# The fourth sum of weight quarters in the MLP's down units: from an adding transfer to VectorE

### What does this kernel compute?

```
D_MODEL, SEQ, DEPTH, D_FF = 2048, 256, 2, 8192
def squared_relu_mlp(x, w1, w2):
    return jnp.square(jax.nn.relu(x @ w1)) @ w2
def reference(x, ...):
    h = x
    for i in range(DEPTH):
        y = diff_attention(h, ...) if i % 2 == 0 else gla(h, ...)
        h = layer_norm(DN_ALPHA * h + y, ln_g[i, 0], ln_b[i, 0])
        f = squared_relu_mlp(h, mlp_w1[i], mlp_w2[i])
        h = layer_norm(DN_ALPHA * h + f, ln_g[i, 1], ln_b[i, 1])
    return h
```

### Which lines change?

VectorE gets a third weight sum in each unit, right behind `down_lo` of product 3: it adds slot d (W10, as it was loaded for product 3) into slot a. GpSimd's adding transfer for the same sum is left out, and ScalarE's `hi` of product 6 waits for VectorE's count. The load that overwrites slot d, the next unit's first quarter, gets a wait for this sum. The count `t_summed` now grows by three in a unit.

```
--- before.py
+++ after.py
@@ -450,6 +449,7 @@
                     sp.wait_ge(lo_ready, at + P_AT[3] + 1)
+                    sp.wait_ge(t_summed, 3 * (FGS * m + i) + 3)
                     load_down(m, i + 1, first_slot(i + 1), 0, 0)
@@ -498,12 +498,9 @@
-                    pool.wait_ge(t_summed, 2 * u + 1)
+                    pool.wait_ge(t_summed, 3 * u + 1)
                     pool.dma_start(raw[:, 1], w_2[m][:, t:t + KPT, c + COLS:c + 2 * COLS], accum_op=ALU.add
                                    ).then_inc(t3_added, 16)
-                    pool.wait_ge(lo_ready, 4 * (G_MLP[m] + 2 + FG * i) + P_AT[2] + 1)
-                    pool.dma_start(raw[:, first_slot(i)], w_2[m][:, t:t + KPT, c:c + COLS], accum_op=ALU.add
-                                   ).then_inc(t4_added, 16)
@@ -1348,11 +1345,11 @@
                 elif p in (1, 2):
-                    act.wait_ge(t_summed, 2 * u + p)
+                    act.wait_ge(t_summed, 3 * u + p)
                 elif p == 4:
                     act.wait_ge(t3_added, 16 * u + 16)
                 else:
-                    act.wait_ge(t4_added, 16 * u + 16)
+                    act.wait_ge(t_summed, 3 * u + 3)
@@ -1954,10 +1951,10 @@
             def t_sum(m, i, c, j):
                 f = i + (G_MLP[m] + 2 - AHEAD_MLP[m])
-                a = first_slot(c)
-                dve.wait_ge(raw_full[j], 16 * f + 16)
+                a, b = first_slot(c), j if j < 3 else first_slot(c + 1)
+                dve.wait_ge(raw_full[b], 16 * f + 16)
                 dve.wait_ge(lo_ready, 4 * (FG * i + (G_MLP[m] + 2)) + P_AT[j - 1] + 1)
-                dve.tensor_tensor(raw[:, a], raw[:, a], raw[:, j], ALU.add).then_inc(t_summed, 1)
+                dve.tensor_tensor(raw[:, a], raw[:, a], raw[:, b], ALU.add).then_inc(t_summed, 1)
@@ -2044,6 +2041,7 @@
                 down_lo(m, i, c, 2)
                 down_lo(m, i, c, 3)
+                t_sum(m, i, c, 3)
                 up_lo(m, i, 3)
                 form_lo_of(S3, formed)
                 form_sum(S4, formed)
```

More of the change, by code:

```diff
@@ L282, in build @@
         t3_added = sem("t3_added")
-        t4_added = sem("t4_added")
         relu_done = sem("relu_done")
```

### What does the profiler show before the change?

One profiled execution on the slowest core, in us unless ns is written; L12 is line 12 of the kernel. 1 busy time (PEld: TensorE's weight loads), 2 busy tenths in 40 slices (PEclk: granted clock), 3 DMA queues, 4 the chain that ended last, 5 costly groups with the idle time before them and its releaser, 6 DMA issues.

```text
span 2126.6 us, 27191 instructions
## 1 busy us (share of the span) xinstructions
PE 2114.9 (99%) x10970; PEld 1815.3 (85%) x10970; DVE 1693.5 (80%) x1443; ACT 1172.9 (55%) x1043; POOL 183.9 (9%) x151
## 2 busy tenths in 40 slices
PE   9999999999999999999999999999999999999998
PEld 8888888988888888888898888889888888888886
DVE  5555549978988988989777445598888989989887
ACT  5443445556656656655564444445656666666562
POOL 3000000300000000000030111102000000000000
PEclk9999999999999999999999999999999999999999
DMA  9545546578989879887746544665789889888884
GB/s 308 177 139 199 174 159 227 195 230 259 259 233 291 241 230 290 243 252 221 265 152 229 179 158 158 233 221 205 213 251 262 254 237 261 251 262 256 228 254 153
DMA packets 237532, 478.91 MB, mean 225 GB/s; under 512 B 7728, under 2 KB 7728, under 8 KB 236400
## 3 DMA queue, kind: packets, MB, share of 16 engines
q1 hardware_dynamic: 204928, 406.61, 54.1%
q0 software_dynamic: 32064, 70.00, 17.9%
q10 hardware_dynamic: 432, 0.79, 0.1%
HBM read 475.27 MB, written 2.10 MB: 224 GB/s over the span
## 4 chain that ended last, share of the span: by engine, by line
PE 98%; DVE 1%; ACT 0%; DMA 0%; issue 0%; POOL 0%; ACTq 0%
PE ps L614 66%; PE ps L940 8%; PE ps L938 8%; PE ps L944 8%; PE ps L818 2%; PE ps L880 1%; PE ps L875 1%; PE ps L873 1%; PE ps L685 1%; DMA res<-in_x_dram 0%; DVE res L1736 0%; ACT hi L1155 0%; DVE ln_stats L1710 0%; PE ps L1119 0%; PE ps L783 0%; DVE res L1585 0%
## 5 line engine op out<-in xcount | busy, mean ns | idle before, releaser
L614 PE MATMUL ps<-X,hi 128*128 128x512 f32 (+1 forms) x3008 | 697.5, 377 | 1.9 <-ACT work L1474 1.2
L614 PEld LDWEIGHTS ps<-X,hi 128*128 128x128 f32 x3008 | 549.3, 188 | 102.1 <-ACT work L1474 1.4
L1357 ACT ACTIVATE hi<-raw 128x2048 fp32r<-128x2048 f32 x196 | 372.6, 1915 | 232.5 <-DVE raw L1960 150.7
L1946 DVE TENSOR_TENSOR lo<-raw,hi 128x2048 fp32r<-128x2048 f32 x196 | 444.5, 2285 | 20.4 <-PE ps L944 11.2
L1565 DVE TENSOR_TENSOR lo<-raw,hi 128x2048 fp32r<-128x2048 f32 x136 | 314.1, 2323 | 143.8 <-ACT hi L1155 142.2
L1155 ACT ACTIVATE hi<-raw 128x2048 fp32r<-128x2048 f32 x151 | 287.4, 1915 | 198.3 <-PE ps L614 158.9
L614 PE MATMUL ps<-X,lo 128*128 128x256 f32 x2816 | 387.0, 283 | 0.0
L614 PEld LDWEIGHTS ps<-X,lo 128*128 128x128 f32 x2816 | 373.2, 191 | 12.8
L1946 DVE TENSOR_TENSOR lo<-up_raw,hi 128x2048 fp32r<-128x2048 f32 x112 | 255.8, 2284 | 32.3 <-PE ps L614 32.3
L614 PE MATMUL ps<-hi,X 128*128 128x512 f32 x768 | 245.0, 394 | 0.0
L1341 ACT ACTIVATE hi<-up_raw 128x2048 fp32r<-128x2048 f32 x112 | 214.3, 1913 | 25.4 <-PE ps L944 11.2
(11 more groups left out here) (240 smaller groups left out, 2364.6 us busy)
## 6 DMA issues: line engine op xcount, KB each, us to landing
raw<-in_mlp_w_dram SPq DMA_DIRECT2D x144, 1024.0 KB, 8.2
up_raw<-in_mlp_w_dram SPq DMA_DIRECT2D x112, 1024.0 KB, 7.8
raw<-in_mlp_w_dram POOLq DMA_DIRECT2D x56, 1024.0 KB, 9.6
raw<-in_gla_w_in_dram SPq DMA_DIRECT2D x48, 1024.0 KB, 5.2
raw<-in_attn_w_qkv_dram SPq DMA_DIRECT2D x47, 1024.0 KB, 5.2
raw<-in_attn_w_o_dram SPq DMA_DIRECT2D x16, 1024.0 KB, 6.3
raw<-in_gla_w_o_dram SPq DMA_DIRECT2D x16, 1024.0 KB, 5.3
work<-in_ln_g_dram POOLq DMA_DIRECT2D x4, 1024.0 KB, 6.6
```

The lines of the kernel that those rows point to most:

```text
L614: return pe.matmul(o, w, m, start=start, stop=stop)
L1357: act.activation(hi[:, P_AT[p] % 4], raw[:, slot], ACT.Copy).then_inc(hi_ready, 2 if p == PRODUCTS - 1 else 1)
L1946: dve.tensor_tensor(lo[:, at % 3], src, hi[:, at % 4].bitcast(F32), ALU.subtract).then_inc(lo_ready, n)
```

### How long did it take before?

| what | value |
|---|---|
| time, median of 3 runs | 2128.31 us (2127.29 to 2128.35) |
| the profiled execution | 2128.34 us, span of its instructions 2126.6 us |
| TensorE's mean granted clock | 0.999 of full speed |
| TensorE busy | 2114.9 us, 99% of the span |
| VectorE busy | 1693.5 us, 80% |
| ScalarE, GpSimd busy | 1172.9 us (55%), 183.9 us (9%) |
| moved from and to HBM | 478.91 MB, mean 225 GB/s |

### Faster or slower?

Slower: a run takes 0.63% more time than it did.

The changed kernel takes 2141.86 us (median of 4 runs, 2140.55 to 2141.99) where the kernel before took 2128.33 (4 runs, 2127.29 to 2128.45): 1.0063 times as long, with a 95% interval of 1.0046 to 1.0081, 13.5 us slower.

What follows compares the result with a forecast made beforehand. TensorE's matmuls were taken to bound the kernel; stalls before product 4, 11 x 0.92 + 3 x 1.19 = 13.7 us, added to 2128.3 gave 2142.0 us, forecast case 2139 to 2146 (0.65), range 2136 to 2150 (0.8).

Steps and rivals of the forecast that it cites:

- TensorE is the limit, and the transfer returns nothing: In the MLPs, TensorE's matmuls set unit length; removing the transfer returns below 0.4 us, taken as 0.
- The delay of 2.20 us and the room of 1.28: Even units: the sum delays product 2's read-out 2.20 us against 1.28 us room; TensorE stands 0.92 us before product 4.
- Three units at 1.19 us: First unit of each MLP and last even unit: less room, so a stall of 1.19 us each before product 4.
- Odd units stall nobody, and tie VectorE to TensorE again: Odd units: VectorE's idle gaps swallow sum and carried delay; the second gap has 1.6 us left, units stay 41.3 us.
- 0.36 us left at product 6: Even units: product 6's low load keeps 0.36 us of room after VectorE's `lo`, so no second stall.
- The delay isn't hidden: Even units, against the rival that shorter VectorE rows without the transfer hide the delay: no change, 2126 to 2132 us, chance 0.07.
- SyncE's added wait: Load of the next unit's first quarter waits for the sum, about 2.2 us later; 1.4 us cover, costed at nothing.

Runs made afterwards that it cites:

- the partial sums: Changed kernel, but the fourth sum adds only two or three of the quarter's four row blocks: 2127.78 us with two, 2132.82 us with three.
- the last one: Changed kernel, but in even units product 2's read-out stands earlier and product 3's later: 2127.78 us, 1.0002 of the kernel before.

### Why was the prediction right?

The forecast was 2142.0 us; 2141.86 were measured, and the mechanism is the one foreseen. That the two agree to 0.14 us is partly luck, since executions of the changed kernel differ by 1.4 us. The fair comparison is the loss alone: 13.7 us were forecast, and the stretch lost 13.48.

*TensorE is the limit, and the transfer returns nothing.* Shown by the kernel without the sum: 0.03 us in the stretch, less than can be told, for a bound of 0.4.

*The delay of 2.20 us and the room of 1.28.* Shown from both sides by the partial sums, with the corner between 1.14 and 1.67 us. Product 4's load in the unit shown stood at 555.36 before and stands at 557.75; of these 2.39 us, 0.28 come from the start of the program (445.03 for 444.75), 1.19 from the first unit's stall (474.22 for 472.75, less the 0.28), and 0.92 are its own. The row lists 0.85 us of idle time ahead of that load, a little less than the lateness. What counts is the growth of the unit, 0.92 by the windows.

*Three units at 1.19 us.* This is the one term that was mis-sized: there were two, the first units of the MLPs. The last even unit got the usual 0.9. In the kernel before it had been 0.3 us nearer to its limit in that execution, and I read this as a property of the unit. It isn't one: the profile of the kernel without the sum has it again, that with the sum in odd units alone has not, and why is open. The sum by the right count is 12 x 0.92 + 2 x 1.19 = 13.4 us, where 13.48 were measured.

*Odd units stall nobody, and tie VectorE to TensorE again.* Shown by the run with the sum in odd units alone, and by the window of 41.30 us. The gap left ahead of add p3 is 2.12 us, for the at least 1.6 that I had by bounds.

*0.36 us left at product 6, the step that I trusted least.* 0.43 less the way to TensorE, on the trace. Once the stall at product 4 is taken away this place does become the next limit, as the kernel with one read-out moved shows.

*The delay isn't hidden.* One rival wanted VectorE to be held up by GpSimd's issue of the transfer. The `lo` of products 2 and 3 took 4.49 us beside that issue (542.72 in the earlier trace rows) and take 4.49 without it (544.19 above), so there was nothing to win back. This tests the issue of a transfer, and says nothing of GpSimd instructions that read SBUF themselves, with which the prediction compared it.

*SyncE's added wait costs nothing.* It is in all kernels with the full sum, also in the last one, which is as fast as before.

### What carries over to other kernels?

Work that is moved to an engine with idle time costs nothing only if that time lies ahead of the rows that are waited for: follow the engine's list from the place of insertion to the next idle gap, and hold each row's new end against its reader. If one row is late, look for what can be moved behind or ahead of it before giving up the change. Bytes that nobody waits for are worth nothing: here 29 MB, 6% of the traffic, gave back no time.

### What did the runs show of the hardware that I had not expected?

At the program's very end TensorE does a few float32 matmuls after pauses of its weight loads of 1.83 and 1.73 us. In the profiled execution of before its granted clock there is 0.50, the lower of its two levels (1.2 GHz); in that of the changed kernel, after the same pauses, it is 1.00:

```profile
2120.00:2122.00 2.00, 2.00 (x4) 0.87 (x3) 0.94 (x2) 0.00 (x0) 0.00 (x0) 0.50 0.37 139
```
```profile
2133.70:2135.70 2.00, 1.63 (x4) 0.38 (x2) 1.90 (x4) 0.00 (x0) 0.00 (x0) 1.00 0.45 167
```

From the first to the last of the last four weight loads it is 2.53 us in the first and 1.28 in the second, so this part of the program is 1.25 us longer or shorter by the level. The start of the first MLP also varies, from 443.71 to 445.37 us over the kernels here, whose lists ahead of it are the same. What share each has in the spread of one kernel's times (2127.3 to 2128.4 us before; one run of 2140.55 us of the changed kernel, the profiled one, beside three of 2141.8 to 2142.0) isn't shown, since only one execution of each was profiled. Both can matter: the kernel without the sum took 2127.23 us with the lower level at its end, but it was the one that began its first MLP at 443.71:

```profile
2119.00:2121.00 2.00, 2.00 (x4) 0.89 (x3) 1.03 (x3) 0.00 (x0) 0.00 (x0) 0.50 0.47 175
```

What decides which level is granted was not tried. Without the stretch on TensorE these two would have hidden differences of half a microsecond.
